# Convolution taps in pieces beside the value projection and the attention steps, and the layer norm beside the sample's attention

### What does this kernel compute?

```python
q, k, v, u = project_in(rmsnorm(yp, mix_norm[l]), w_in[l])
o_a = merge_by_denominator([dilated_branch_prompt(q, k, v, slopes, wdw, dil)
                            for (wdw, dil) in DILATED_BRANCHES])
u_ext = jnp.pad(u, ((0, 0), (CONV_WIDTH - 1, 0), (0, 0)))
o_b = conv_branch(u_ext, conv_w[l], conv_b[l], conv_ln_g[l], conv_ln_b[l])
yp = yp + jnp.concatenate([o_a.reshape(Bp, S, WIDTH_A).astype(yp.dtype), o_b], axis=-1) @ w_out[l]

def conv_branch(u_ext, conv_w, conv_b, ln_g, ln_b):
    y = lax.conv_general_dilated(u_ext, conv_w[:, None, :], window_strides=(1,), padding='VALID',
                                 dimension_numbers=('NWC', 'WIO', 'NWC'),
                                 feature_group_count=u_ext.shape[-1])
    return jax.nn.silu(layernorm(y + conv_b, ln_g, ln_b))
```

### Which lines change?

The 124 taps are no longer one loop. Twelve are sent at once, five after the split of each of the value weights 1 to 3, the rest up to 72 after the last scaling of keys, three after each of the first ten attention steps, 16 after the last step, and the last six after the sample's scores are masked. On TensorE the sum of the layer norm's mean moves from ahead of the attention steps to behind them, the sum of squares to behind the last step's output; both now use bank 3. The norm's subtraction and squares move with them, and ScalarE takes the root straight from PSUM instead of from a copy. The sample's convolution on GpSimd moves from after k 1 to after the whole loop of weights, while the copy of its new rows moves ahead, to after k 0. Since U is now read until late, the tile mix lies over columns of x that are no longer used.

```diff
--- before.py
+++ after.py
@@ -315,7 +315,7 @@
     U = aft("U", [P, CT, UW])
     assert aft.end <= ROOTS
 
-    mix = at(MIXED, "mix", [P, KT, 2, T2], F32R)
+    mix = at(0, "mix", [P, KT, T1], F32R)[:, :, T2:3 * T2].rearrange("p k (a n) -> p k a n", a=2)
     aft = Region(R5 + 1024)
     Qblk = aft("Qblk", [P, CT, H * TS])
     PTs = aft("PTs", [P, KEYB + 1, H * TS])
@@ -388,6 +388,7 @@
     NX = len(xsteps)
     conv_ops = [(c, j) for pair in range(CT // 2) for j in range(CONVW) for c in (2 * pair, 2 * pair + 1)]
     NCONV = len(conv_ops)
+    TAPS_U, TAPS_K, TAPS_V, TAPS_STEP, TAPS_LAST = 12, 5, 72, 3, 6
     FINAL_DOWN = NC * KT * (NF // 2 - 1)
 
     def step_scores(n):
@@ -777,12 +778,6 @@
                     mm = three(ps[0:VROWS, t, :], hh[:, k, rows], hl[:, k, rows], whi, wlo, k == 0, k == KT - 1)
             mm.then_inc(S("v_done"), 1)
 
-        pe.wait_ge(S("conv"), NCONV)
-        pe.wait_ge(S("sconv"), 1)
-        for c in range(CT):
-            mm = pe.matmul(ps[:, 6, 0:T2], ones[:], y[:, c], start=(c == 0), stop=(c == CT - 1))
-        mm.then_inc(S("ln_mean"), 1)
-
 
         def scores(n):
             c, b = steps[n]
@@ -832,10 +827,6 @@
         pe.wait_ge(S("v_out"), VACT)
         pe.wait_ge(S("v_out_last"), VT - VACT)
         scores(1)
-        pe.wait_ge(S("ln_sq"), 1)
-        for c in range(CT):
-            mm = pe.matmul(ps[:, 7, 0:T2], ones[:], ysq[:, c], start=(c == 0), stop=(c == CT - 1))
-        mm.then_inc(S("ln_var"), 1)
         for n in range(NSTEP):
             if n == NSTEP - 2:
                 sample_scores()
@@ -843,11 +834,13 @@
                 scores(n + 2)
             turn(n)
             if n >= 1:
-                if n == 1:
-                    pe.wait_ge(S("ln_xc"), CT)
-                if n == 2:
-                    pe.wait_ge(S("ln_copied"), 1)
                 output(n - 1)
+
+        pe.wait_ge(S("conv"), NCONV)
+        pe.wait_ge(S("sconv"), 1)
+        for c in range(CT):
+            mm = pe.matmul(ps[:, 3, 0:T2], ones[:], y[:, c], start=(c == 0), stop=(c == CT - 1))
+        mm.then_inc(S("ln_mean"), 1)
         pe.wait_ge(S("sp_done"), 1)
         pe.wait_ge(S("pt_out"), NSTEP)
         for t in range(KEYB):
@@ -856,6 +849,10 @@
         mm = pe.transpose(ps[0:TS, 5, 2 * QR:3 * QR], Ss[:, OLDKEYS:NKEY], ident[0:QR, 0:QR])
         mm.then_inc(S("spt_done"), 1)
         output(NSTEP - 1)
+        pe.wait_ge(S("ln_sq"), 1)
+        for c in range(CT):
+            mm = pe.matmul(ps[:, 3, 0:T2], ones[:], ysq[:, c], start=(c == 0), stop=(c == CT - 1))
+        mm.then_inc(S("ln_var"), 1)
 
         pe.wait_ge(S("o_out"), 2 * NSTEP)
         pe.wait_ge(S("spt_out"), 3)
@@ -1224,10 +1221,6 @@
                 act.wait_ge(S("conv_in"), 32)
                 act.dma_start(O["conv"], Us[:, :, TS:PAD + TS]).then_inc(S("conv_stored"), 16)
 
-        act.wait_ge(S("ln_xc"), CT)
-        act.activation(ysq[:], y[:], ACT.Square).then_inc(S("ln_sq"), 1)
-
-
         def exp(n):
             act.wait_ge(S("s_masked"), n + 1)
             if n >= 4:
@@ -1279,8 +1272,10 @@
         act.copy(PTs[0:TS, KEYB], ps[0:TS, 5, 2 * H * TS:3 * H * TS]).then_inc(S("spt_out"), 1)
         outputs(NSTEP - 1)
 
-        act.wait_ge(S("ln_copied"), 1)
-        act.activation(rsl[:], rsl[:], ACT.Sqrt, bias=eps[:], scale=1.0 / WA).then_inc(S("ln_std"), 1)
+        act.wait_ge(S("ln_xc"), CT)
+        act.activation(ysq[:], y[:], ACT.Square).then_inc(S("ln_sq"), 1)
+        act.wait_ge(S("ln_var"), 1)
+        act.activation(rsl[:], ps[:, 3, 0:T2], ACT.Sqrt, bias=eps[:], scale=1.0 / WA).then_inc(S("ln_std"), 1)
         for c in range(CT):
             act.wait_ge(S("ln_out"), c + 1)
             act.activation(mixT[:, CT + c], y[:, c], ACT.Silu, bias=vecs[:, V_LB + c:V_LB + c + 1]
@@ -1670,7 +1665,11 @@
 
         dve.wait_ge(S("conv_in"), 32)
 
-        for i, (c, j) in enumerate(conv_ops):
+        def conv_taps(begin, end):
+            for i in range(begin, end):
+                conv_tap(i, *conv_ops[i])
+
+        def conv_tap(i, c, j):
             dst = y[:, c, TS:T2].rearrange("p (s m) -> p s m", s=SEGS)
             src = U[:, c].rearrange("p (s m r) -> p s r m", s=SEGS, r=4)[:, :, j % 4, j // 4:j // 4 + SEGOUT]
             if j == 0:
@@ -1683,16 +1682,19 @@
                 dve.scalar_tensor_tensor(out=dst, in0=src, scalar=taps[:, c, j:j + 1], in1=dst, op0=ALU.mult,
                                          op1=ALU.add).then_inc(S("conv"), 1)
 
+        conv_taps(0, TAPS_U)
+        for j in range(1, CT):
+            dve.wait_ge(lo_done, SPLIT_AT["v", j] + 1)
+            conv_taps(TAPS_U + TAPS_K * (j - 1), TAPS_U + TAPS_K * j)
+        dve.wait_ge(S("k_scaled"), NC * CT)
+        conv_taps(TAPS_U + TAPS_K * (CT - 1), TAPS_V)
+
         dve.wait_ge(S("v_done"), CT)
         dve.wait_ge(S("roots_out"), 2)
         for t in range(VACT, VT):
             dve.tensor_scalar(vtok[:, t], ps[0:VROWS, t, :], rst[0:VROWS, MT + t:MT + t + 1], None, ALU.mult
                               ).then_inc(S("v_out_last"), 1)
 
-        dve.wait_ge(S("ln_mean"), 1)
-        for c in range(CT):
-            dve.scalar_tensor_tensor(out=y[:, c], in0=ps[:, 6, 0:T2], scalar=-1.0 / WA, in1=y[:, c], op0=ALU.mult,
-                                     op1=ALU.add).then_inc(S("ln_xc"), 1)
         def mask(n):
             dve.wait_ge(S("s_done"), n + 1)
             dve.wait_ge(S(f"pb_in{n % 3}"), 16 * (n // 3 + 1))
@@ -1712,11 +1714,10 @@
         for n in range(NSTEP):
             if n + 1 < NSTEP:
                 mask(n + 1)
-            if n == 0:
-                dve.wait_ge(S("ln_var"), 1)
-                dve.tensor_copy(rsl[:], ps[:, 7, 0:T2]).then_inc(S("ln_copied"), 1)
             normalise(n)
-
+            if n < NSTEP - 2:
+                conv_taps(TAPS_V + TAPS_STEP * n, TAPS_V + TAPS_STEP * (n + 1))
+        conv_taps(TAPS_V + TAPS_STEP * (NSTEP - 2), NCONV - TAPS_LAST)
 
         QR = H * TS
         dve.wait_ge(S("ss_done"), 1)
@@ -1724,10 +1725,15 @@
         dve.tensor_tensor_reduce(out=Ss[:], in0=ps[0:QR, 0:3, :].rearrange("p b n -> p (b n)")[:, 0:NKEY],
                                  in1=sbias[:], scale=-0.125, scalar=3.0e38, op0=ALU.add, op1=ALU.min,
                                  accum_out=sstat[0:QR, 0:1]).then_inc(S("ss_masked"), 1)
+        conv_taps(NCONV - TAPS_LAST, NCONV)
         dve.wait_ge(S("ss_exp"), 1)
         inverse(sstat[0:QR, 2:3], sstat[0:QR, 1:2])
         dve.tensor_scalar(Ss[:], Ss[:], sstat[0:QR, 2:3], None, ALU.mult).then_inc(S("sp_done"), 1)
 
+        dve.wait_ge(S("ln_mean"), 1)
+        for c in range(CT):
+            dve.scalar_tensor_tensor(out=y[:, c], in0=ps[:, 3, 0:T2], scalar=-1.0 / WA, in1=y[:, c], op0=ALU.mult,
+                                     op1=ALU.add).then_inc(S("ln_xc"), 1)
         dve.wait_ge(S("ln_std"), 1)
         inverse(rsl[:], rsl[:])
         dve.wait_ge(S("ln_xc"), CT)
@@ -1884,11 +1890,12 @@
                 part = kT[:, j, c0:c0 + cn]
                 pool.tensor_tensor(part, part, rs[:, c], ALU.mult).then_inc(S("k_scaled"), 1)
 
-        def sample_conv():
-
+        def sample_rows():
             pool.wait_ge(S("glu"), CT)
             pool.wait_ge(S("conv_in"), 32)
             pool.tensor_copy(Us[:, :, PAD:PAD + TS], uT[:, :, 0:TS]).then_inc(S("us_new"), 1)
+
+        def sample_conv():
             pool.wait_ge(S("us_new"), 1)
 
             pool.wait_ge(S("perm_done"), 2 * CT)
@@ -1933,9 +1940,9 @@
                 if j == 0:
                     pool.wait_ge(*NI.after("rstd", NC))
                 scaled_keys(j)
-            if (n, j) == ("k", 1):
-                sample_conv()
-
+            if (n, j) == ("k", 0):
+                sample_rows()
+        sample_conv()
 
         pool.memset(Qblk[:], 0.0).then_inc(S("sample_q"), 1)
         pool.wait_ge(S("sample_q"), 1)
```

### What did one profiled run look like?

One profiled execution on the slowest core, in us unless ns is written; L12 is line 12 of the kernel. 1 busy time (PEld: TensorE's weight loads), 2 busy tenths in 40 slices (PEclk: granted clock), 3 DMA queues, 4 the chain that ended last, 5 costly groups with the idle time before them and its releaser, 6 DMA issues.

```text
span 1005.7 us, 15226 instructions; the slowest of 8 cores (995.2 to 1005.7 us)
## 1 busy us (share of the span) xinstructions
PE 902.6 (90%) x5857; PEld 853.1 (85%) x5857; DVE 584.0 (58%) x995; ACT 416.0 (41%) x754; POOL 615.0 (61%) x344
## 2 busy tenths in 40 slices
PE   4889799999999999999999980889878998999996
PEld 4869799999999999999889970665577787999996
DVE  5889864754755665575832399043285556544434
ACT  6454435434434434434643110154453444444342
POOL 3566568667667767767766299830173445766760
PEclk9899999999999999999999995799897977999998
DMA  8456124124134124223354200358353224656650
GB/s 255 143 161 174 42 85 126 44 84 126 43 85 126 50 79 124 66 84 124 98 177 147 75 1 0 116 164 244 123 212 133 84 106 147 239 209 243 220 220 31
DMA packets 36451, 125.99 MB, mean 125 GB/s; under 512 B 5089, under 2 KB 7649, under 8 KB 35265
## 3 DMA queue, kind: packets, MB, share of 16 engines
q1 hardware_dynamic: 35012, 118.32, 36.9%
q10 hardware_dynamic: 1239, 5.42, 1.7%
q0 software_dynamic: 128, 1.28, 0.5%
HBM read 118.83 MB, written 6.17 MB: 124 GB/s over the span
## 4 chain that ended last, share of the span: by engine, by line
PE 62%; DVE 17%; issue 11%; DMA 3%; ACT 3%; POOL 2%; DVEq 0%; SPq 0%; ACTq 0%; POOLq 0%
PE ps L549 13%; PE ps L551 13%; PE ps L550 13%; PE ps L886 8%; PE ps L1015 5%; PE ps L889 3%; DMA pb<-in_prompt_bias 2%; DVE rs L1752 1%; DVE x L1501 1%; DVE rs L1423 1%; DVE sqt L1529 1%; DVE hl L1436 1%; DVE hx L1758 1%; DVE h L1758 1%; DVE hf L1448 1%
## 5 line engine op out<-in xcount | busy, mean ns | idle before, releaser
L1870 POOL TENSOR_TENSOR wl<-raw,wh 128x1024 fp32r<-128x1024 f32 (+1 forms) x170 | 438.9, 2597 | 219.0 <-ACT wh L1043 218.5
L1043 ACT CAST wh<-raw 128x1024 fp32r<-128x1024 f32 (+1 forms) x170 | 167.9, 995 | 139.0 <-issue 55.9
L549 PE MATMUL ps<-hh,wh 128*128 128x300 f32 (+2 forms) x464 | 143.1, 308 | 4.4 <-DVE hf L1491 4.4
L551 PE MATMUL ps<-hl,wh 128*128 128x300 f32 (+2 forms) x464 | 143.2, 309 | 0.0
L550 PE MATMUL ps<-hh,wl 128*128 128x300 f32 (+2 forms) x464 | 143.1, 308 | 0.0
L1870 POOL TENSOR_TENSOR wl<-wsum,wh 128x1024 fp32r<-128x1024 f32 x40 | 99.0, 2484 | 71.6 <-ACT wh L1043 71.6
L549 PE MATMUL ps<-hidh,wh 128*128 128x300 f32 x352 | 107.5, 306 | 1.8 <-DVE x L1501 1.2
L886 PE MATMUL ps<-h,wh 128*128 128x368 f32 x352 | 106.3, 369 | 3.2 <-DVE h L1758 3.2
L551 PE MATMUL ps<-hidl,wh 128*128 128x300 f32 x352 | 105.8, 300 | 0.0
L550 PE MATMUL ps<-hidh,wl 128*128 128x300 f32 x352 | 105.4, 299 | 0.0
L549 PE MATMUL ps<-hsumh,wh 128*128 128x300 f32 x320 | 96.1, 300 | 1.1 <-issue 1.1
(11 more groups left out here) (254 smaller groups left out, 1947.6 us busy)
## 6 DMA issues: line engine op xcount, KB each, us to landing
raw<-in_split SPq DMA_DIRECT2D x170, 512.0 KB, 5.0
wd<-in_direct SPq DMA_DIRECT2D x22, 512.0 KB, 4.4
pb<-in_prompt_bias SPq DMA_DIRECT2D x12, 281.2 KB, 8.1
Kc<-in_cache_k SPq DMA_DIRECT2D x4, 640.0 KB, 9.9
Vc<-in_cache_v SPq DMA_DIRECT2D x5, 512.0 KB, 8.8
x<-in_xT SPq DMA_DIRECT2D x4, 600.0 KB, 14.0
perm<-in_conv_places POOLq DMA_DIRECT2D x1, 1249.5 KB, 13.0
out_kT<-kT ACTq DMA_DIRECT2D x1, 1200.0 KB, 8.8
```

The costliest lines, as they stand in the source:

```text
L549: pe.matmul(out, w_hi, a_hi, start=first, stop=False, skip_group_check=more)
L551: return pe.matmul(out, w_hi, a_lo, start=False, stop=last, skip_group_check=more)
L1043: act.copy(wh[:, u % SLOTS, ks], src).then_inc(hi_done, 1)
L1870: pool.tensor_tensor(wl[:, u % SLOTS, ks], src, wh[:, u % SLOTS, ks].bitcast(F32), ALU.subtract).then_inc(lo_done, 1)
```

### What were the times without the change?

| what | value |
|---|---|
| median of 3 runs | 1008.94 us (1007.21 to 1036.93) |
| the profiled execution's own time | 1007.51 us |
| its span (slowest core, core 6) | 1005.7 us |
| spans of the eight cores | 995.2 to 1005.7 us |
| TensorE busy, whole span | 902.6 us, 90% |
| VectorE, ScalarE, GpSimd busy | 584.0, 416.0, 615.0 us |
| mean granted TensorE clock, cores of the two dies (median) | 0.949 and 0.947 of full speed |

### Did it help?

Change in run time: -3.3%.

The changed kernel takes 974.12 us (median of 4 runs, 973.74 to 1017.38) against 1008.08 us of the kernel before beside it. The ratio is 0.9668, with a 95% interval of 0.9646 to 0.969: 3.3% faster. In a second comparison, on another chip, it was 0.9647 (0.959 to 0.9704). The longest of the spread-out times belong to runs in which a die was disturbed; the ratios leave them out.

What follows compares the result with a forecast made beforehand. TensorE waiting for GpSimd, itself waiting for VectorE's unbroken taps, was taken as the bound, with attention bound by transfers. 39.5 - 2 + 1.5 - 4.5 = 34.5 us gained gave about 975 us, range 966 to 985.

Steps and rivals of the forecast that it cites:

- The value projection was forecast to end 39.5 us earlier: Value projection on TensorE: splits done before the long tap group, so it ends near 620 instead of 659.2 us.
- The blocked stretch of GpSimd then lies under the value projection, where nothing waits for it.: Value projection: the group of 45 taps (20 us) goes out after the four value weights are split; no cost counted.
- Attention stays bound by the transfers, which begin once the projection is done and so shift with it: Attention steps: bias and cache transfers bound them; 2 us lost to taps, 1.5 us gained by moving the norm's sums.
- The norm's return at the end: End of attention: last taps 1 us, the mean's matmuls 1.5 us, squares and variance's matmuls about 2 us; 4.5 us lost.
- The sum: Whole kernel: 39.5 - 2 + 1.5 - 4.5 = 34.5 us gained, so about 975 us.
- The strongest objection: Attention: taps block GpSimd's sample convolution and output weights; twelve steps stretch 3 us each, 36 us lost, kernel at 1011 us.

### Why was the prediction right, and the step that missed?

The prediction said 975 us, and the kernel took 974.12, 3.3% less than before (interval 3.1 to 3.5%).

The main cause is that TensorE no longer waits for GpSimd in the value projection, and that those of the convolution's taps that do not fit beside it found a place where nothing waits for them. Before, VectorE sent its 124 taps without a break, about 54 us of work. Each tap but four reads two tensors from SBUF, and while they followed each other GpSimd could not do the split that the second value weight needs: 48.36 us instead of 2.38. TensorE was idle for 29.66 us. The change sends the taps in groups around the three splits, and the value projection ends 47.2 us after the first tap instead of 86.5.

Two changed kernels show this. With the run made unbroken again and all else of the change kept, the split of the second value weight took 45.7 us on seven cores, TensorE was idle for 27.0 us on the slowest, and the kernel was back at 0.9967 of the time before. On the eighth core of that run the split happened to get in after 19 us, and TensorE waited only 3.0 us for it. With the unbroken run of the kernel before, but the second input of each tap taken from PSUM (which leaves out the accumulation), the split took 2.41 us in the middle of it and the kernel ran in 0.9761 of the time.

Breaking the run is only half of it. With the taps broken up but all of them still ahead of attention, and the norm and the sample's convolution where they were, the splits of the value weights took 2.4 us, the projection ended 48.2 us after the first tap, and the kernel gained nothing (1.0018, interval 0.9983 to 1.0052): on the slowest core TensorE waited 30.8 us for VectorE's last taps instead. The gain needs both, the groups and the 52 taps that moved into and behind the attention steps (the norm, which needs all taps, has to move with them). The sample's convolution is no large part of it: left in its old place, it let the projection end within 1.0 us of the changed kernel's 47.2.

Point by point:

- The value projection was forecast to end 39.5 us earlier. Measured from the first tap it ended 39.3 us earlier. Right, and by the mechanism that was named.
- "The blocked stretch of GpSimd then lies under the value projection, where nothing waits for it." This is the step that missed. GpSimd is not always the one that is blocked. One of its splits of output weights got in among the long group of 45 taps, the last one ahead of VectorE's reading of the values, on every core, and three more did on five of the eight; for each of them one tap took 2.5 us instead of 0.44. VectorE then took the values 6.8 us after the projection's end, and TensorE waited 5.7 us on the slowest core. With those splits held back until the taps were done, VectorE took the values at once on all cores. In time no difference was measured (0.9653 against 0.9647 of the kernel before), and in two traces on one chip the stage was 117.4 us long against 117.8, where only three cores of the changed kernel were late.
- "Attention stays bound by the transfers, which begin once the projection is done and so shift with it", with 2 us lost for three taps in each of ten steps and 1.5 us gained at the start: half a microsecond net. Partly wrong. The transfers are paced by the masking of scores, not by the projection: with all taps ahead of attention the projection ended 32 us before VectorE took the values, and attention took 36.6 us all the same. On the slowest core of the changed kernel VectorE did not wait for a bias at all (16.5 us in nine waits before); there TensorE was busy for 30.41 of 31 us and VectorE for 28.74. From VectorE's taking of the values to the sample's scores it took 34.1 us instead of 36.3 in the median; on the three cores with the values in time it took 35.2 to 36.9, and TensorE waited 3.9 us there for VectorE's normalised scores. From the projection's end to the sample's scores it took 39.8 us instead of 36.4: a loss of 3.4 us instead of 0.5.
- The norm's return at the end was sized at 4.5 us. It is 4.1 us in the median (20.2 against 16.1 us from the sample's scores to its values), and 5.0 on the slowest core, where the variance's matmuls took 2.46 instead of 1.48 us at a granted clock of 0.65 instead of 1.00.
- The sum was 34.5 us, and the medians of the times differ by 34.0. The stage gave only 30.8 us; the first tap came 1.9 us earlier in the profiled run, which the change does not explain, and the remaining 1.3 us are not explained either; they lie within the interval. So the mechanism was right, one term was 3 us too good, and that the time came within 1 us of the forecast is in part luck.
- The strongest objection, that taps in each step would shut GpSimd out and stretch the steps by 3 us, did not come about: on the slowest core the sample's convolution took 7.84 us for its 31 products, against 6.35 before, and nothing waited for it; the twelve steps took no longer than before.

### What carries over to other kernels?

When one engine's cheap instruction takes 20 times its usual time, look at what the neighbour engine does without a pause in just that stretch; here a long run of VectorE instructions with two SBUF inputs starved GpSimd, and through it TensorE. Breaking such a run pays only if its pieces go where their own end is not waited for either: move the wait and you have gained nothing. And a group of such instructions can itself be delayed by the work that it was expected to block, so leave it some slack before its own end is waited for.

### What did the runs show that was not expected?

- A split that arrives among taps with two SBUF inputs either runs at once, and one tap takes 2.5 us, or waits through many of them, from 4 to 46 us beyond its own time. Taps overlap, one starting each 0.44 us and lasting 0.55 us. The Trainium skill, page "SBUF — State Buffer", section "SBUF: two separate sides", says that whichever instruction starts first has the shared pair of ports for that whole instruction, and the other one blocks; here the wait was not over with one instruction but outlasted over a hundred (46 us at one tap each 0.44 us). What decides was not found. In four traces a waiting split got in at the two tensor_scalar taps, which read one tensor: at 613.86 us in the changed kernel (five cores), on three cores in its second trace, on one core of the unbroken run (623.57 us), and on four with all taps ahead of attention. In the kernel before (0.80 us for the two), on seven cores of the unbroken run and on the other cores of the changed kernel the same two taps let nothing in, and the split waited until the run was over.
- With one SBUF input and one from PSUM the taps took the same time (26.70 us for 60, against 26.45) and shut nobody out.
- Short waits went with a lower granted clock. On the slowest core of the changed kernel TensorE worked for 1.27 us between 617.3 and 625.7 us; the granted clock was 1.00 until 620 us, 0.82 from 620 to 622 and 0.50 (the lower of its two levels, 1.2 GHz) from 622 to 628. The eight score matmuls behind the wait took 4.49 us, where four took 1.20 us in later steps, so eight would take 2.4 us at that rate. The late values are not the only cause: on core 0, where they came in time and the longest wait was 3.0 us, the clock also went down, to 0.50 from 626 to 628 us.
- Chips differ: the same kernel before took 1008, 1024 and 1038 us in three comparisons. The ratios of the changed kernel, 0.9668 and 0.9647, agree.
